# High-part matmuls ahead of low-part ones, and 41 groups in seven products instead of 33, in the up and down projections of a hybrid decoder block

### What does this kernel compute?

```python
hn = rms_norm(h, mix_norm_w[layer])
proj = hn @ w_in[layer]
...
h = h + (g_attn * y_attn + g_ssm * y_ssm) @ w_out[layer]
u = rms_norm(h, mlp_norm_w[layer]) @ w_up[layer]
h = h + jnp.square(jax.nn.relu(u)) @ w_down[layer]
```

### What does the change do?

The tables that say which groups go in seven products, in which order groups run and at which step VectorE and ScalarE do side work are changed: three groups instead of two in the second up pair (`m % 4 == 1`), two instead of one in the first down pair (`m % 4 == 2`), 41 instead of 33 over the 16 pairs. A product is parted into `high`, two matmuls with the rounded weights, and `low`, the one with the weights' low part. A classical group's unit does its eight high matmuls first and then its four low ones, and a wait for the low part stands only ahead of these; a group in seven is arranged in the same manner. The squaring of the up result is made in two halves on ScalarE, and on VectorE the additions that free the banks stand ahead of the next group's low parts, the sums of weights later at two steps.

```diff
-UP_SEVEN_LATE = (0, 3)
+UP_SEVEN_LATE = (0, 3, 5)
-DOWN_SEVEN_FIRST = (0,)
+DOWN_SEVEN_FIRST = (0, 5)
-UP_ORDER_LATE = (0, 1, 2, 4, 3, 5, 6, 7)
+UP_ORDER_LATE = (0, 1, 2, 3, 4, 5, 6, 7)
...
-SUMS_AT = (6, 5, 5, 6)
+SUMS_AT = (6, 6, 6, 6)
+SUMS_LATE = ((1, 6), (2, 3))
-FORMS_HI = ((1, 4), (2, 2), (2, 4))
-FORMS_LO = ((1, 5), (2, 5), (2, 6))
+FORMS_HI = ((1, 4), (2, 2), (2, 3))
+FORMS_LO = ((1, 5), (2, 3), (2, 4))
...
-                def product(bank, xh, xl, wh, wl):
+                def high(bank, xh, xl, wh):
...
-                    mm(dst, xh, wh, start=first, stop=False)
-                    mm(dst, xh, wl, start=False, stop=False)
-                    return mm(dst, xl, wh, start=False, stop=(left[bank] == 0))
+                    mm(ps[bank], xh, wh, start=first, stop=False)
+                    mm(ps[bank], xl, wh, start=False, stop=False)
+
+                def low(bank, xh, wl):
+                    left[bank] -= 1
+                    return mm(ps[bank], xh, wl, start=False, stop=(left[bank] == 0))
...
                         pe.wait_ge(hi_ready, n + 1)
-                        pe.wait_ge(lo_ready, n + 1)
...
+                        for tiles in ((0,), (1,)) if at_end else ((0, 1),):
+                            for t in tiles:
+                                for kk in range(UK):
+                                    kt = UK * s + kk
+                                    high(C_BANK[t][a], x_hi[:, kt, t * P:(t + 1) * P], x_lo[:, kt, t * P:(t + 1) * P],
+                                         whi[sl][:, kk, :])
+                            pe.wait_ge(lo_ready, n + 1)
+                            for t in tiles:
+                                for kk in range(UK):
+                                    last = low(C_BANK[t][a], x_hi[:, UK * s + kk, t * P:(t + 1) * P], wlo[sl][:, kk, :])
...
                     if j == 0:
-                        p5_p7()
-                        p6()
-                        p2_p3()
+                        own_high(p1)
+                        sum_high(p5, p7)
+                        own_low(p1).then_inc(unit_used, 1)
+                        sum_low(p5)
+                        sum_low(p7).then_inc(t_used, 1)
+                        sum_high(p6)
+                        sum_low(p6)
+                        own_high(p2, p3)
+                        own_low(p2)
+                        own_low(p3).then_inc(unit_used, 1)
+                        sum_high(p4)
+                        sum_low(p4).then_inc(t_used, 1)
                     else:
-                        p2_p3()
-                        p5_p7()
-                        p6()
-                    p4()
+                        own_high(p1, p2, p3)
+                        own_low(p1).then_inc(unit_used, 1)
+                        own_low(p2)
+                        own_low(p3).then_inc(unit_used, 1)
+                        sum_high(p5, p7)
+                        sum_low(p5)
+                        sum_low(p7).then_inc(t_used, 1)
+                        sum_high(p6, p4)
+                        sum_low(p6)
+                        sum_low(p4).then_inc(t_used, 1)
...
-                A(ust[:, :, :], ust[:, :, :], ACT.Square).then_inc(r_ready, 1)
+                A(ust[:, a:4:2, :], ust[:, a:4:2, :], ACT.Square).then_inc(r_ready, 1)
...
-                    if early(*follow(m, j, 2)):
+                    if early(*follow(m, j, 2)) and (k, j) not in SUMS_LATE:
                         t_sums(*follow(m, j, 2))
                     if m and j == 0:
-                        if (m - 1) % 4 >= 2:
-                            mlp_lo(*nxt, only=0)
                         bank_sums(m - 1)
-                        if (m - 1) % 4 < 2:
-                            mlp_lo(*nxt, only=0)
-                        mlp_lo(*nxt, only=1)
+                        mlp_lo(*nxt)
...
+                    if early(*follow(m, j, 2)) and (k, j) in SUMS_LATE:
+                        t_sums(*follow(m, j, 2))
+                    if m and k in LOW_AT and j in LOW_AT[k]:
+                        f_lo(m - 1, LOW_AT[k].index(j))
```

More of the change, by code:

```diff
@@ L1093, in mlp_pair @@
                 begun = [False] * 8
-                def product(bank, xh, xl, wh, wl):
+                def high(bank, xh, xl, wh):
                     first = not begun[bank]
                     begun[bank] = True
-                    left[bank] -= 1
                     if bank in (0, 1, 6, 7) and first and m:
                         pe.wait_ge(c_free, 2 * m - 1 if bank < 2 else 2 * m)
-                    dst = ps[bank]
-                    mm(dst, xh, wh, start=first, stop=False)
-                    mm(dst, xh, wl, start=False, stop=False)
-                    return mm(dst, xl, wh, start=False, stop=(left[bank] == 0))
+                    mm(ps[bank], xh, wh, start=first, stop=False)
[3 more added lines that the diff above has]
+                    return mm(ps[bank], xh, wl, start=False, stop=(left[bank] == 0))
                 def classical(j, what):
@@ L1110, in classical @@
                         sl = n % SLOTS
+                        at_end = m == PAIRS - 1 and j == QUADS - 1 and i == 1
                         inputs_ready(s)
                         pe.wait_ge(hi_ready, n + 1)
-                        pe.wait_ge(lo_ready, n + 1)
[L1114 to L1119, removed]
+                        for tiles in ((0,), (1,)) if at_end else ((0, 1),):
[8 more added lines that the diff above has]
+                                    last = low(C_BANK[t][a], x_hi[:, UK * s + kk, t * P:(t + 1) * P], wlo[sl][:, kk, :])
+                            if at_end and tiles == (0,):
                                 last.then_inc(tail_pe, 1)
@@ L1142, in x_form @@
                         return s_hi[:, f, i, :], s_lo[:, f, i, :]
[L1144 to L1173, removed]
@@ L1175, in seven_products @@
-                    p1()
-                    if j == 0:
-                        p5_p7()
-                        p6()
-                        p2_p3()
-                    else:
-                        p2_p3()
-                        p5_p7()
-                        p6()
-                    p4()
+                    p1, p2, p3 = (P1_BANK, x_tile(0, 0), 1), (0, x_tile(1, 0), 2), (1, x_form(3), 3)
+                    p5, p7, p6, p4 = (P5_BANK, x_form(0), 0), (P7_BANK, x_form(2), 1), (P6_BANK, x_form(1), 2), (6, x_tile(1, 1), 3)
@@ new lines, in own_high, with own_low, sum_high @@
+                    def own_high(*products):
+                        for bank, (xh, xl), i in products:
+                            pe.wait_ge(hi_ready, n + (2 if i == 3 else 1))
+                            high(bank, xh, xl, wh[:, i, :])
+                    def own_low(product):
+                        bank, (xh, xl), i = product
+                        pe.wait_ge(lo_ready, n + (2 if i == 3 else 1))
+                        return low(bank, xh, wl[:, i, :])
+                    def sum_high(*products):
+                        for bank, (xh, xl), i in products:
+                            pe.wait_ge(t_hi, 2 * v + 1 + i // 2)
+                            high(bank, xh, xl, t_hi_[:, i, :])
@@ new lines, in sum_low @@
+                    def sum_low(product):
+                        bank, (xh, xl), i = product
+                        pe.wait_ge(t_lo, 2 * v + 1 + i // 2)
+                        return low(bank, xh, t_lo_[:, i, :])
+                    if j == 0:
+                        own_high(p1)
[10 more added lines that the diff above has]
+                        sum_low(p4).then_inc(t_used, 1)
+                    else:
+                        own_high(p1, p2, p3)
[8 more added lines that the diff above has]
+                        sum_low(p4).then_inc(t_used, 1)
@@ L1732, in relu, with square @@
                         A(pair, banks[:, 6 * t:6 * t + 2, :], ACT.Relu, scale=rstd2[:, t:t + 1]).then_inc(c_free, 1)
-            def square(m):
+            def square(m, a):
                 p = m // 4 * 2 + m % 4
-                if seven(m):
-                    act.wait_ge(r_ready, p + 2 * sum(1 for i in range(m + 1) if i % 4 < 2 and seven(i)))
-                else:
+                if a == 0 and not seven(m):
                     act.wait_ge(c_free, 2 * m + 2)
-                A(ust[:, :, :], ust[:, :, :], ACT.Square).then_inc(r_ready, 1)
+                elif a == 0:
+                    act.wait_ge(r_ready, 4 * p)
+                A(ust[:, a:4:2, :], ust[:, a:4:2, :], ACT.Square).then_inc(r_ready, 1)
             def r_halve(m, a):
@@ L1744, in r_halve @@
                 dst = r_half1[:, :, 0:NTOK, :] if a else r_half0[:, :, :, :]
+                act.wait_ge(r_ready, 4 * p + 1 + a)
                 if a:
                     act.wait_ge(r_halved, 2 * p + 1)
[L1747 to L1750, removed]
+                elif p:
+                    act.wait_ge(f_joined, 2 * p)
                 A(dst, ust[:, a:4:2, :].bitcast(u16).rearrange("p t (n a) -> p a t n", a=2), ACT.Copy).then_inc(r_halved, 1)
```

(11 more changed lines are left out.)

### What did one profiled run look like?

The page is one execution under the profiler, slowest core; times in us unless marked ns, Lnnn a source line. Parts: engine busy times, 40 slices in busy tenths (PEclk is TensorE's granted clock), DMA queues, the critical chain, the costliest instruction groups (busy, mean ns, idle before and its releaser), DMA issues.

```text
span 1983.4 us, 25770 instructions
## 1 busy us (share of the span) xinstructions
PE 1971.6 (99%) x9007; PEld 1628.3 (82%) x9007; DVE 1489.6 (75%) x1769; ACT 1241.1 (63%) x1419; POOL 175.1 (9%) x179
## 2 busy tenths in 40 slices
PE   9999999999999999999999999999999999999999
PEld 8888888888887888888888888888888788888877
DVE  5777777777788767677675556577898799888878
ACT  6666666767776555555774444557756855865773
POOL 2110120112232111210000000000000000000000
PEclk9999999999999999999999999999999999999999
DMA  7777888889997666666896766767767756776864
GB/s 249 206 206 200 214 209 204 213 228 240 246 225 225 199 199 191 192 199 182 228 239 198 213 203 233 215 212 212 211 213 214 226 195 192 227 216 193 229 204 161
DMA packets 332194, 419.54 MB, mean 212 GB/s; under 512 B 147248, under 2 KB 147696, under 8 KB 331840
## 3 DMA queue, kind: packets, MB, share of 16 engines
q1 hardware_dynamic: 331184, 415.23, 73.1%
q10 hardware_dynamic: 448, 2.24, 0.3%
q0 software_dynamic: 464, 0.77, 0.2%
HBM read 382.46 MB, written 2.16 MB: 194 GB/s over the span
## 4 chain that ended last, share of the span: by engine, by line
PE 91%; DVE 5%; ACT 2%; issue 1%; DMA 0%; DVEq 0%; ACTq 0%
PE ps L804 20%; PE ps L805 20%; PE ps L806 20%; PE ps L1103 9%; PE ps L1105 9%; PE ps L1104 9%; DVE wlo L2393 2%; PE ps L983 1%; ACT whi L1697 1%; PE ps L752 1%; ACT f_st L1763 1%; DVE ust L2426 0%; DVE fT_lo L2501 0%; DVE t_sum L2414 0%; PE ps L970 0%
## 5 line engine op out<-in xcount | busy, mean ns | idle before, releaser
L1828 DVE TENSOR_TENSOR wlo<-raw,whi 128x1024 fp32r<-128x1024 f32 x450 | 569.5, 1273 | 328.5 <-ACT whi L1214 326.9
L1214 ACT ACTIVATE whi<-raw 128x1024 fp32r<-128x1024 f32 x450 | 473.2, 1057 | 323.7 <-PE ps L806 313.4
L804 PE MATMUL ps<-whi,xT_hi 128*128 128x512 f32 x1268 | 498.3, 393 | 0.0
L806 PE MATMUL ps<-whi,xT_lo 128*128 128x512 f32 x1268 | 493.7, 389 | 0.0
L805 PE MATMUL ps<-wlo,xT_hi 128*128 128x512 f32 x1268 | 493.6, 389 | 0.0
L806 PEld LDWEIGHTS ps<-whi,xT_lo 128*128 128x128 f32 x1268 | 238.0, 188 | 50.3
L804 PEld LDWEIGHTS ps<-whi,xT_hi 128*128 128x128 f32 x1268 | 238.1, 188 | 49.1 <-issue 1.4
L805 PEld LDWEIGHTS ps<-wlo,xT_hi 128*128 128x128 f32 x1268 | 238.2, 188 | 47.2
L1697 ACT ACTIVATE whi<-raw 128x1024 fp32r<-128x1024 f32 x187 | 192.1, 1053 | 118.2 <-PE ps L1105 118.2
L2393 DVE TENSOR_TENSOR wlo<-raw,whi 128x1024 fp32r<-128x1024 f32 x156 | 184.6, 1221 | 50.1 <-ACT whi L1697 50.1
L1103 PE MATMUL ps<-whi,fT_hi 128*128 128x512 f32 x416 | 162.3, 390 | 2.7 <-DVE fT_lo L2501 2.7
(11 more groups left out here) (358 smaller groups left out, 2915.7 us busy)
## 6 DMA issues: line engine op xcount, KB each, us to landing
raw<-in_w_in SPq DMA_DIRECT2D x319, 512.0 KB, 4.3
raw<-in_w_up SPq DMA_DIRECT2D x128, 512.0 KB, 4.2
raw<-in_w_down SPq DMA_DIRECT2D x128, 512.0 KB, 4.7
raw<-in_w_ssm_out SPq DMA_DIRECT2D x64, 512.0 KB, 4.2
raw<-in_w_attn_out SPq DMA_DIRECT2D x32, 512.0 KB, 3.9
raw<-in_w_out SPq DMA_DIRECT2D x32, 512.0 KB, 4.6
arow<-arows SPq DMA_DIRECT2D x16, 512.0 KB, 4.9
x_in<-in_x SPq DMA_DIRECT2D x4, 512.0 KB, 8.3
```

The lines of the kernel that those rows point to most:

```text
L804: mm(dst, xh, whi[sl][:, kk, :], start=(s == 0 and kk == 0), stop=False)
L806: last = mm(dst, xl, whi[sl][:, kk, :], start=False, stop=(s == US - 1 and kk == UK - 1))
L1214: A(whi[s % SLOTS][:, :, :], raw[s % SLOTS][:, :, :], ACT.Copy).then_inc(hi_ready, 1)
L1828: V.tensor_tensor(wlo[s % SLOTS][:, :, :], raw[s % SLOTS][:, :, :], fp(whi[s % SLOTS][:, :, :]), ALU.subtract).then_inc(lo_ready, 1)
```

### How long did it take before?

| | before |
|---|---|
| median of 3 runs | 1986.88 us (1985.86 to 1988.96) |
| profiled execution | 1985.47 us |
| its span | 1983.4 us |
| PE busy | 1971.6 us, 99% |
| PEld busy | 1628.3 us, 82% |
| DVE busy | 1489.6 us, 75% |
| ACT busy | 1241.1 us, 63% |
| chain that ended last | PE 91%, DVE 5%, ACT 2%, issue 1% |
| granted clock of TensorE | 1.00 |

### What was predicted before the run?

The prediction took TensorE to bound the up/down part: 1986.9 us, less 5.5 for removed matmuls, less 2 for shorter waits, plus 2 for new stalls, gives 1981.4 us, with a range of 1975 to 1988.

### Faster or slower?

The edit cost 2.5% of the run time.

The changed kernel takes 2035.94 us (median of 5 runs, 2034.37 to 2037.11) against 1985.9 us before on the same chip: a ratio of 1.0249, 95% interval 1.0237 to 1.0261. It is slower by 50 us, where 1981.4 us was forecast.

A forecast was written before the change was run, and what follows sets the result against it.

The forecast's parts named there:

- 24 matmuls: Up and down projections: eight more groups in seven products remove 24 matmuls at 0.23 us each, 5.5 us gained.
- The waits for the weights' low parts: TensorE's waits for low parts in the projections, 1.5 us, of which the reordering would remove part.
- the addition into `h`: TensorE's waits for the addition that frees banks, 1.2 us; putting it ahead of a subtraction on VectorE would help.
- VectorE's added work: A group in seven costs VectorE 4.5 us more than a classical one, in each of eight pairs.
- the new stalls: TensorE stalls from VectorE's added work, 0.3 us in each of eight pairs, 2 us lost in all.
- VectorE's *amount* of work: Second up pair: VectorE would be busy some 39 of 40.8 us, 96%, in an order with waits for ScalarE.
- The slack of the reordering: Classical units want low parts about 1.8 us later: 2 of 2.7 us of waits gained, much of VectorE's added work covered.
- the waits for the activations' low parts: TensorE's waits for the rounded activations' low parts in the projections would stay; no gain was counted.
- The other side: VectorE can't catch up: 3 us in each of four second up pairs, 1 us each first down pair; about 1995 us.

### Why was the prediction wrong?

**What was right.** The change does take 24 matmuls away (9007 to 8983) at about 0.23 us each, 5.4 us. The waits for the weights' low parts (1.5 us) and for the addition into `h` (1.2 us) did go. VectorE's added work was put at 4.5 us in each of eight pairs, 36 us; it grew by 32.7 us (1489.6 to 1522.3).

**The step that failed: the new stalls, taken as 0.3 us in each of eight pairs, 2 us in all.** Measured were 36.8 us more of TensorE idle and 19.5 us more in its remaining matmuls. The main cause is the order in which the added groups' preparation stands in the queues of VectorE and ScalarE, at two places of every four pairs. With every instruction kept and only the order on these two engines changed at both places, the kernel took 1994.19 us in place of 2035.94: 41.8 of the 50 us. The prediction looked for the danger in VectorE's *amount* of work (39 of 40.8 us in a second up pair, 96%). That limit is not the one met: in the second up pair of the second four VectorE is busy 37.08 of 46.00 us after the change, 81%, and towards the pair's end it stands idle for 2.99 us at a stretch, waiting for ScalarE. With only the order changed it is busy 36.79 of 42.00 us in that pair, while TensorE is busy 41.64. (The window from which the prediction took 34.55 us also began 4 us ahead of the pair and ended 5.5 us before it did; for the pair itself it was 36.06 of 42.98 before the change.) What counts is the path:

- In the first down pair, ScalarE joins the activations behind the rounding of the added group's sums, these stand behind VectorE's sums, these behind a low part, and this behind a unit of TensorE: 10.9 us in series, against 5.4 us of matmuls. TensorE stood for 5.47 us. With the joining put ahead of that rounding alone, this wait was 0.83 us and the kernel took 2022.0 us; the next group then waited 2.80 us.
- At the end of the second up pair, VectorE makes the next weights' sums ahead of adding up the banks that TensorE needs. TensorE stood for 3.17 us. With these sums put back into VectorE's idle time alone, it was 0.58 us and the kernel took 2026.2 us.

Each made alone, these two moves take off 14 and 10 us. The 41.8 us came with both and with further moves of the same kind, on the same two engines at the same places; the share of each of those is open.

The Trainium skill's page PSUM — Partial Sum Buffer ("Engine vs sequencer instructions") says that the queues of ScalarE and VectorE are "strict FIFO". The trace agrees: ScalarE stands idle 5.01 us in front of a rounding whose input isn't there, and issues a later one only behind it.

**A second term was not in the sum at all: the clock.** Behind these waits TensorE was granted half its clock, 1.2 GHz, and matmuls started 0.43 us apart in place of 0.227. A mean clock of 0.988 puts this at some 49 us of half clock, partly idle; 84 matmuls start at that level and take some 17 us more than at 0.227 us each, most of the 19.5 us by which the remaining matmuls took longer. A stall of 5.47 us was therefore paid about one and a half times: in the first four, 12 matmuls behind it took 0.2 us more each, 2.4 us.

**The slack of the reordering was overrated.** It was counted as a gain of 2 us, and as a cover for most of VectorE's new work. Alone, with the groups and tables as before, the reordered code made 1988.61 us, 1.0008 of before (0.9998 to 1.0017): in sum nothing. Two up pairs became shorter, 83.6 us in place of 85.2 in the second four, and two down pairs longer, 86.5 in place of 85.2. The slack is for low parts of the *weights*. The long new waits are for the activations' low part and for banks to be free, which this slack doesn't cover. The prediction said that the waits for the activations' low parts stay; with the reordered code alone they rose from 2.7 to 6.5 us, and why was not tested.

**The other side was seen, but too small.** The prediction gave it as 3 us in each of four second up pairs and 1 us in each first down pair, for about 1995 us, by VectorE's load. The place at the second up pair's end was named rightly, and its wait of 3.17 us is near the 3 us named, though the reason given was not the one found. The larger one, ScalarE's queue in the first down pair, was not: without that pair's added group the kernel took 2010.12 us, 26 us less than with it, while without the second up pair's added group it took 2024.81 us, 11 us less.

### What carries over to other kernels?

Ahead of a count of busy time, follow each new piece of work to the queue that it enters, and list what stands behind it there: a rounding inserted on one engine delays whatever that engine does next, and through it the other engines. Where the bottleneck engine's input comes by a serial path over several engines, compare the length of that path with the work that the engine has left, not their busy shares. When a wait of some microseconds appears on TensorE, look at the granted clock behind it before costing it by its own length.

### What was not expected of the hardware?

Which waits bring the clock down can't be read from the length of one wait. In the changed kernel, at the start of the first down pair, waits of 3.17, 0.81 and 0.72 us within some 8 us were followed by a clock of 0.50; with VectorE's sums of weights put back into its idle time, so that the first of them was 0.58 us and the other two the same, the clock stayed at 1.00. With the reordered code and the groups as before, a wait of 2.31 us was followed by 1.00 (1749 to 1753 us) and one of 2.10 us at the same place of the next four by 0.50 (1922 to 1924 us). With ScalarE's joining of the activations put ahead of the rounding of the added group's sums, one of 2.80 us kept 1.00 in the first four and had 0.50 behind it in the second. The four waits of 5.47 us in the changed kernel all start with a matmul at the slow pace, 0.79 us in its record. In the first of them the clock was still 1.00 in the middle of the wait (1412 to 1414 us), and 0.50 from 1417 to 1420 us, with TensorE busy all the time: part of the price is paid after the wait is over.
